# A decoder trunk on eight cores: attention loads in parts, reordered query rotation, and 1/sqrt by Ln and Exp

### Which function is being tuned?

```python
def layer_norm(x, g, b):
    mu = jnp.mean(x, -1, keepdims=True)
    var = jnp.mean(jnp.square(x - mu), -1, keepdims=True)
    return (x - mu) * lax.rsqrt(var + 1e-5) * g + b

def post_norm(x, y, gate, g, b):
    return layer_norm(ALPHA * x + (1 + gate) * y, g, b)

def dilated_mixer(h, positions, k_ctx, v_ctx, w_q, w_out, is_prompt):
    q = rope((h @ w_q).reshape(B, T, 3 * 16, 64), positions)   # x1*cos - x2*sin, x2*cos + x1*sin
    for g, dil in enumerate((1, 4, 16)):                         # windows 128, 512, 2048
        # prompt: banded causal attention on every dil-th key; sample: 129 gathered keys of cache and new rows
        o, lse = dilated_group(q[:, :, g], k_ctx, v_ctx, dil, 128)
    w = softmax(stack(lses), axis=0)
    return einsum('gbth,gbthe->bthe', w, stack(outs)) @ w_out

# trunk, each layer:
y = swiglu(modulate(x, sh1, sc1), w_ffn1_up, w_ffn1_down);  x = post_norm(x, 0.5 * y, g1, ...)
y = mixer(modulate(x, sh2, sc2));                           x = post_norm(x, y, g2, ...)
y = swiglu(modulate(x, sh3, sc3), w_ffn2_up, w_ffn2_down);  x = post_norm(x, 0.5 * y, g3, ...)
```

### Which lines change?

- Query rotation: the sine product of the unit before now stands ahead of the cosine product of a unit. The sample units use small buffers of their own, and VectorE does their sums, not GpSimd. ScalarE's layer-norm work in this stage stands one unit later than VectorE's.
- Attention loads: the K and V of the next chunk are loaded in three parts, each behind a query load, where they were loaded at once ahead of it. The mask's load and half of the zeroing of the query tiles stand earlier.
- Sample steps: transpose and scores one set earlier, their Exp, masks and sums one set earlier, the value part where it was.
- Layer norm: 1/sqrt(v) is Exp(-0.5 Ln(v)), both on ScalarE; VectorE's reciprocal is gone.
- Output projection: the modulation for FFN 3 of the first two tiles is on VectorE, not ScalarE.

```diff
@@ layer norm
-        e.activation(out=rs, in_=va, func=AF.Sqrt, bias=EPSP, scale=1.0).then_inc(a_sd, 1)
+        e.activation(out=rs, in_=va, func=AF.Ln, bias=EPSP, scale=1.0).then_inc(a_sd, 1)
+        e.wait_ge(a_sd, L + 1)
+        e.activation(out=rs, in_=rs, func=AF.Exp, scale=-0.5).then_inc(a_rs, 1)
...
         e.tensor_tensor(out=va, in0=e2_ps, in1=va, op=ALU.subtract).then_inc(v_var, 1)
-        e.wait_ge(a_sd, L + 1)
-        e.reciprocal(out=rs, in_=rs).then_inc(v_rs, 1)
...
-        e.wait_ge(v_rs, LNT[li, lo] + 1)
+        e.wait_ge(a_rs, LNT[li, lo] + 1)
...
+    def dve_mod1(e, dst, lo, n, k, mod_t, sh_oc, sc_oc, li_before):
+        e.wait_ge(a_xn, xn_no(li_before, lo, k) + 1)
+        e.tensor_scalar(out=dst[:, k, :], in0=x[:, k, lo:lo + n], scalar1=mod_t[:, sc_oc + k, 0:1], scalar2=mod_t[:, sh_oc + k, 0:1],
+                        op0=ALU.mult, op1=ALU.add).then_inc(v_mod, 1)
...
@@ query projection
         for u, (c, g, lo, n) in enumerate(QU):
-            e.wait_ge(v_qt1, u + 1)
-            e.wait_ge(v_qt2, u + 1)
-            t1, t2 = q_t1[u % 2][:, 0:n], q_t2[u % 2][:, 0:n]
-            if u > NQ0:
-
-                e.wait_ge(g_qo, u)
+            if u == QN[5, 0, 1024]:
+
+                e.wait_ge(p_qp, QN[2, 2, T] + 1)
+                e.dma_start(out=t_msk, in_=msk_d).then_inc(d_msk, 16)
+                e.wait_ge(g_qo, QST[5, 0, 1024])
+                pool_att_init(e, 0)
+                e.wait_ge(g_init, 3)
             if lo < T:
                 i = QST[c, g, lo]
+                e.wait_ge(v_qt1, u + 1)
+                e.wait_ge(v_qt2, u + 1)
                 if i >= 4:
                     e.wait_ge(d_qst[i % 4], 16 * (i // 4))
-                e.tensor_tensor(out=q_st[i % 4], in0=t1, in1=t2, op=ALU.add).then_inc(g_qo, 1)
-            else:
-                if c == 0 and g == 0:
-                    e.wait_ge(g_init, 1)
-                for hh in range(2):
-                    r = slice(hh * 64, hh * 64 + 64)
-                    m = e.tensor_tensor(out=qbd[r, c, :, hh * 12 + g * 4:hh * 12 + g * 4 + 4], in0=split_last(t1[r], 4, 4), in1=split_last(t2[r], 4, 4), op=ALU.add)
-                m.then_inc(g_qo, 1)
-        e.wait_ge(g_qo, len(QU))
-        pool_att_init(e)
+                e.tensor_tensor(out=q_st[i % 4], in0=q_t1[i % 2], in1=q_t2[i % 2], op=ALU.add).then_inc(g_qo, 1)
+        e.wait_ge(g_qo, 96)
+        pool_att_init(e, 1)
...
-            if u % 2 == 1 and left:
+            if u % 2 == 0 and u > 0 and left:
                 li, lo_, n_, c_ = left.pop(0)
                 act_ln_x(e, li, lo_, n_, c_)
...
-            dve_q_t1(e, u)
             if u > 0:
                 dve_q_t2(e, u - 1)
+            dve_q_t1(e, u)
...
+    def q_t(u, i):
+        c, g, lo, n = QU[u]
+        return (q_t1, q_t2)[i][QST[c, g, lo] % 2] if lo < T else qs_t[:, i, :]
+
     def dve_q_t1(e, u):
-        n = QU[u][3]
+        c, g, lo, n = QU[u]
         e.wait_ge(a_qxb, u + 1)
-        if u >= 2:
-            e.wait_ge(g_qo, u - 1)
-        e.tensor_tensor(out=q_t1[u % 2][:, 0:n], in0=bank(QBANK[u % 3], n), in1=q_cs(u, 0), op=ALU.mult).then_inc(v_qt1, 1)
+        if lo < T and QST[c, g, lo] >= 2:
+            e.wait_ge(g_qo, QST[c, g, lo] - 1)
+        elif lo >= T and u > NQ0 + 2:
+            e.wait_ge(v_qs, 2 * (c * 3 + g))
+        e.tensor_tensor(out=q_t(u, 0), in0=bank(QBANK[u % 3], n), in1=q_cs(u, 0), op=ALU.mult).then_inc(v_qt1, 1)
     def dve_q_t2(e, u):
-        n = QU[u][3]
+        c, g, lo, n = QU[u]
         e.wait_ge(p_qsw, u + 1)
-        e.tensor_tensor(out=q_t2[u % 2][:, 0:n], in0=bank(u % 2, n), in1=q_cs(u, 1), op=ALU.mult).then_inc(v_qt2, 1)
+        e.tensor_tensor(out=q_t(u, 1), in0=bank(u % 2, n), in1=q_cs(u, 1), op=ALU.mult).then_inc(v_qt2, 1)
+        if lo >= T:
+
+            e.wait_ge(v_qt1, u + 1)
+            e.wait_ge(v_qt2, u + 1)
+            if c == 0 and g == 0:
+                e.wait_ge(g_init, 1)
+            for hh in range(2):
+                r = slice(hh * 64, hh * 64 + 64)
+                e.tensor_tensor(out=qbd[r, c, :, hh * 12 + g * 4:hh * 12 + g * 4 + 4], in0=split_last(qs_t[r, 0, :], 4, 4), in1=split_last(qs_t[r, 1, :], 4, 4), op=ALU.add).then_inc(v_qs, 1)
 
...
     def att_step(st):
         return st // 8, st // 2 % 4, st % 2
-    def pool_att_init(e):
-
-        e.wait_ge(v_qt2, NQ0)
-        e.memset(t_qz[0][0][64:128], 0.0).then_inc(g_init, 1)
-        e.memset(t_qz[0][1][0:64], 0.0).then_inc(g_init, 1)
-        e.wait_ge(p_qp, len(QU))
-        e.memset(t_qz[1][0][64:128], 0.0).then_inc(g_init, 1)
-        e.memset(t_qz[1][1][0:64], 0.0).then_inc(g_init, 1)
+    def pool_att_init(e, par):
+
+        if par == 0:
+            e.wait_ge(v_qt1, NQ0)
+            e.wait_ge(v_qt2, NQ0)
+        else:
+            e.wait_ge(p_qsw, len(QU))
+        e.memset(t_qz[par][0][64:128], 0.0).then_inc(g_init, 1)
+        e.memset(t_qz[par][1][0:64], 0.0).then_inc(g_init, 1)
...
@@ attention
-    def sp_kvload(e, c):
+    def sp_kvload(e, c, part):
+
         vt = t_v[c % 2]
-        e.dma_start(out=t_kt[c % 2], in_=kscr[c]).then_inc(d_kt[c % 2], 16)
         o = int(vscr.offset) + c * 192
-        e.dma_start(out=vt[:, 0, :, :], in_=bass.AP(vscr.tensor, o, [[1536, 128], [128 * 1536, 16], [1, 192]])).then_inc(d_vpm[c % 2], 16)
-        for r in range(4):
-            src = bass.AP(vscr.tensor, o + r * 1536, [[4 * 1536, 128], [512 * 1536, 4], [1, 192]])
-            e.dma_start(out=vt[:, 1, r * 4:(r + 1) * 4, :], in_=src).then_inc(d_vpm[c % 2], 16)
-        e.dma_start(out=vt[:, 2, :, :], in_=bass.AP(vscr.tensor, o, [[16 * 1536, 128], [1536, 16], [1, 192]])).then_inc(d_vpm[c % 2], 16)
+        if part == 0:
+            e.dma_start(out=t_kt[c % 2], in_=kscr[c]).then_inc(d_kt[c % 2], 16)
+            e.dma_start(out=vt[:, 0, :, :], in_=bass.AP(vscr.tensor, o, [[1536, 128], [128 * 1536, 16], [1, 192]])).then_inc(d_vpm[c % 2], 16)
+        elif part == 1:
+            for r in range(4):
+                src = bass.AP(vscr.tensor, o + r * 1536, [[4 * 1536, 128], [512 * 1536, 4], [1, 192]])
+                e.dma_start(out=vt[:, 1, r * 4:(r + 1) * 4, :], in_=src).then_inc(d_vpm[c % 2], 16)
+        else:
+            e.dma_start(out=vt[:, 2, :, :], in_=bass.AP(vscr.tensor, o, [[16 * 1536, 128], [1536, 16], [1, 192]])).then_inc(d_vpm[c % 2], 16)
     def sp_qload(e, i):
         c, w = i // 4, i % 4
...
     def sp_att_first(e):
         e.wait_ge(a_xn, xn_no(3, T, KC - 1) + 1)
-        sp_kvload(e, 0)
+        e.wait_ge(v_qt1, NQ0)
         e.wait_ge(v_qt2, NQ0)
+        for part in range(3):
+            sp_kvload(e, 0, part)
         sp_qload(e, 0)
         for hh in range(2):
             src = bass.AP(vscr.tensor, int(vscr.offset) + T * 1536 + hh * 128, [[1536, 16], [192, KC], [1, 64]])
             e.dma_start(out=c_vn[:, :, hh * 64:hh * 64 + 64], in_=src).then_inc(d_vn, 16)
     def sp_att(e):
-        e.wait_ge(p_qp, len(QU))
-        e.wait_ge(g_init, 5)
-        sp_kvload(e, 1)
+        e.wait_ge(p_qsw, len(QU))
         for i in range(1, 32):
             if i >= 2:
                 e.wait_ge(p_s, 6 * (i - 1))
             sp_qload(e, i)
-            if i % 4 == 0 and i // 4 < 7:
-                e.wait_ge(p_vv, 24 * (i // 4))
-                sp_kvload(e, i // 4 + 1)
-
-    def pool_msk(e):
-        e.wait_ge(p_qp, QN[3, 2, T] + 1)
-        e.dma_start(out=t_msk, in_=msk_d).then_inc(d_msk, 16)
+            if i % 4 > 0 and i // 4 < 7:
+                if i % 4 == 1 and i > 1:
+                    e.wait_ge(p_vv, 24 * (i // 4))
+                sp_kvload(e, i // 4 + 1, i % 4 - 1)
...
-                if m % 6 == 1:
+                if m % 6 == 0:
                     pe_smp_t(e, m // 6)
-                elif m % 6 == 3:
+                elif m % 6 == 2:
                     pe_smp_s(e, m // 6)
                 elif m % 6 == 5:
                     pe_smp_v(e, m // 6)
...
             i = st // 2
             e.wait_ge(d_qz[i % 2], 32 * (i // 2 + 1))
             if i < 2:
-                e.wait_ge(g_init, 5)
+                e.wait_ge(g_init, 3 + 2 * i)
         if n >= 2:
             e.wait_ge(a_p, n - 1)
         Q = t_qz[st // 2 % 2][hh]
...
                     e.wait_ge(p_vv, n - 3)
                 lo, hi = att_cols(st, j)
                 e.activation(out=t_P[n % 4][:, lo:hi], in_=slot(n, lo, hi), func=AF.Exp, scale=0.125).then_inc(a_p, 1)
-            if n % 6 == 0 and n > 0:
-                act_smp(e, n // 6 - 1)
+            if n % 6 == 5:
+                act_smp(e, n // 6)
             if n % 3 == 1 and n >= 4:
                 act_att_n(e, (n - 4) // 3)
...
                 dve_att_m(e, n)
             if n % 3 == 2 and n >= 5:
                 dve_att_n(e, (n - 5) // 3)
-            if n % 6 == 2 and n < NSET:
+            if n % 6 == 3 and n < NSET:
                 dve_smp_k(e, n // 6)
-            if n % 6 == 0 and n > 0:
-                dve_smp_m(e, n // 6 - 1)
+            if n % 6 == 5:
+                dve_smp_m(e, n // 6)
```

(26 more changed lines are left out.)

### Where does the old version spend its time?

How to read it: one execution, slowest core, us unless ns; L and a number is a source line. 1 busy time by engine, 2 the same in 40 slices (tenths; PEclk the granted TensorE clock), 3 DMA queues, 4 the chain that set the end, 5 groups by cost and what they waited for, 6 DMA issues and landing times.

```text
span 4435.2 us, 58495 instructions; the slowest of 8 cores (4400.1 to 4435.2 us)
## 1 busy us (share of the span) xinstructions
PE 3191.2 (72%) x20768; PEld 1609.9 (36%) x20768; DVE 1380.8 (31%) x2428; ACT 1426.8 (32%) x2406; POOL 408.0 (9%) x616
## 2 busy tenths in 40 slices
PE   0498995655554698994568989856756668798993
PEld 0243442322222243441223434422335655343441
DVE  0022314333333212214232132155433445622313
ACT  0113214344344322215223231332134555523212
POOL 0000000000000000000100000023432111000000
PEclk9999997787777799997789999989876778899997
DMA  9743334231322343336964434331245553153332
GB/s 196 128 83 54 63 68 75 38 57 19 57 38 57 72 74 60 67 61 119 182 163 96 71 58 76 58 77 39 67 84 109 112 113 65 19 85 54 62 62 96
DMA packets 187337, 347.89 MB, mean 78 GB/s; under 512 B 63872, under 2 KB 133760, under 8 KB 182960
## 3 DMA queue, kind: packets, MB, share of 16 engines
q0 software_dynamic: 98160, 241.92, 33.4%
q1 hardware_dynamic: 88896, 102.24, 7.6%
HBM read 534.90 MB, written 51.10 MB: 132 GB/s over the span
## 4 chain that ended last, share of the span: by engine, by line
PE 54%; DVE 12%; issue 10%; ACT 10%; DMA 7%; SPq 3%; POOL 2%; another core or an unknown queue 1%; DVEq 0%; ACTq 0%; POOLq 0%
PE psF L716 13%; PE psF L698 13%; PE psF L703 12%; DMA k_wada<-w_ada 3%; DVE f_t L538 2%; DMA wada<-w_ada 2%; POOL q_st L1320 2%; PE psF L912 2%; DVE f_t L536 2%; PE psF L1560 2%; ACT f_h L555 1%; ACT x L548 1%; DVE q_t L1425 1%; SPq L1467 1%
## 5 line engine op out<-in xcount | busy, mean ns | idle before, releaser
L698 PE MATMUL psF<-f_h,f_wup 128*128 128x512 bf16 (+1 forms) x3520 | 715.0, 343 | 101.1 <-ACT f_sa L765 41.0
L703 PE MATMUL psF<-f_h,f_wup 128*128 128x512 bf16 (+1 forms) x3520 | 704.3, 340 | 1.7 <-DVE f_g L808 0.7
L716 PE MATMUL psF<-f_g,f_wdn 128*128 128x512 bf16 (+1 forms) x3520 | 645.9, 337 | 8.5 <-DVE f_g L808 8.5
L808 DVE TENSOR_TENSOR f_g<-psF,f_sa 128x512 bf16<-128x512 f32 (+1 forms) x440 | 252.8, 587 | 982.0 <-PE psF L703 846.0
L765 ACT ACTIVATE f_sa<-psF 128x512 f32<-128x512 f32 (+1 forms) x440 | 224.3, 511 | 826.2 <-PE psF L698 826.1
L698 PEld LDWEIGHTS psF<-f_h,f_wup 128*128 128x128 bf16 x3520 | 302.7, 98 | 447.5 <-issue 124.7
L703 PEld LDWEIGHTS psF<-f_h,f_wup 128*128 128x128 bf16 x3520 | 302.7, 98 | 344.8 <-issue 18.5
L716 PEld LDWEIGHTS psF<-f_g,f_wdn 128*128 128x128 bf16 x3520 | 295.2, 97 | 345.5 <-issue 11.2
L490 DVE SCALAR_TENSOR_TENSOR x<-psF,mods,x 128x512 f32<-128x512 f32 x192 | 143.8, 749 | 698.1 <-PE psF L716 613.9
L506 ACT ACTIVATE f_z<-x 128x512 bf16<-128x512 f32 (+1 forms) x200 | 108.5, 542 | 580.4 <-DVE x L490 572.6
L1560 PE MATMUL psF<-t_qz,t_kt 128*128 128x32 bf16 (+2 forms) x1776 | 170.1, 243 | 100.1 <-DMA t_qz<-qscr 87.7
(11 more groups left out here) (206 smaller groups left out, 3593.5 us busy)
## 6 DMA issues: line engine op xcount, KB each, us to landing
f_wup<-w_up POOLq DMA_DIRECT2D x176, 512.0 KB, 5.2
f_wdn<-w_dn POOLq DMA_DIRECT2D x64, 704.0 KB, 7.2
wada<-w_ada POOLq DMA_DIRECT2D x8, 2304.0 KB, 25.7
k_wada<-w_ada POOLq DMA_DIRECT2D x24, 768.0 KB, 16.4
qscr<-q_st SPq DMA_DIRECT2D x96, 128.0 KB, 1.7
t_v<-vscr SPq DMA_DIRECT2D x16, 768.0 KB, 10.5
t_qz<-qscr SPq DMA_DIRECT2D x64, 192.0 KB, 4.9
g_w<-w_in_v POOLq DMA_DIRECT2D x5, 2048.0 KB, 15.8
```

What stands on the lines that cost most here:

```text
L698: m = e.matmul(pa, lhsT=wt[:, 0, k, :], rhs=f_h[:, k, lo - h0:lo - h0 + n], start=(k == 0), stop=(k == KC - 1))
L703: m = e.matmul(pu, lhsT=wt[:, 1, k, :], rhs=f_h[:, k, lo - h0:lo - h0 + n], start=(k == 0), stop=(k == KC - 1))
L716: m = e.matmul(Y, lhsT=f_wdn[w % 2][:, kk, :], rhs=f_g[:, kk, lo - h0:lo - h0 + n], start=(kk == 0), stop=(kk == NJ - 1))
L808: e.tensor_tensor(out=f_g[:, j, lo - h0:lo - h0 + n], in0=bank(2 + u % 2, n), in1=f_sa[u % 2][:, 0:n], op=ALU.mult).then_inc(v_g, 1)
```

### How long did it take before?

| | |
|---|---|
| time, median of 3 runs | 4429.75 us (4426.06 to 4708.81) |
| the profiled execution's own time | 4436.75 us |
| its span, slowest core (5) | 4435.2 us |
| spans of the eight cores | 4400.1 to 4435.2 us |
| granted TensorE clock, mean of each core | 0.872 to 0.880 |
| busy: TensorE matmul / weight loads | 3191.2 us (72%) / 1609.9 us (36%) |
| busy: VectorE / ScalarE / GpSimd | 1380.8 / 1426.8 / 408.0 us (31%, 32%, 9%) |
| chain of work that ended last | TensorE 54%, VectorE 12%, issue 10%, ScalarE 10%, DMA 7%, SyncE's queue 3%, GpSimd 2% |

### What happened to the run time?

Change in run time: -5.5%.

| | before | after |
|---|---|---|
| median, runs of one comparison | 4427.9 us | 4185.1 us |
| ratio, with its 95% interval | | 0.9454 [0.9433, 0.9475] |
| profiled execution: time / span of the slowest core | 4436.75 / 4435.2 us | 4187.32 / 4185.8 us |
| granted TensorE clock, mean of each core | 0.872 to 0.880 | 0.889 to 0.893 |
| busy: TensorE matmul | 3191.2 us | 3155.3 us |

A forecast was written before the change was run, and what follows sets the result against it. TensorE was taken as the bound from query projection to last FFN, gains being its lost waits: 70 + 65 + 35 + 10 + 20 = 200, 4430 - 200 = 4230; allowing for waits reappearing, 4245 us, between 4165 and 4330.

The forecast's parts named there:

- 70 from the query rotation: Query rotation: sine product first and GpSimd only on prompt units cut TensorE's 114 us of swap-matmul waits by 70.
- 65 loads: Attention: K and V loads in parts, queries first, take back 65 of 87.7 us in seven query-load waits.
- 35 sample steps: Attention: one more set in between nearly removes 48.0 us of waits for the sample's probabilities; 35 us gained.
- 10 start: Start of attention: earlier zeroing of the query tiles and earlier mask load give about 10 us.
- 20 from layer norm and modulation: Layer norms: ScalarE Exp replacing VectorE's 2.7 us reciprocal gives about 15 us on the path; modulation on VectorE about 5.
- its slower case: Attention and rotation: 21 query loads late by 8 us lose 168, rotation gains nothing, sample steps await transposes; about 4440 us.
- The strongest counter-case: Query rotation: GpSimd's sums hold up VectorE's products, like a 1566 ns layer-norm product against 0.69 us; rotation gains nothing.

### Why the prediction held, and which terms were off

The forecast was 185 us less (4430 to 4245), by a sum of 200: 70 from the query rotation, 110 from attention (65 loads, 35 sample steps, 10 start), 20 from layer norm and modulation. The kernel went from 4428 to 4185 us. The main cause is the query projection, 136 us of the 249 by which the spans differ: 71 us in its first half from two changes of order, on VectorE and on ScalarE, and 43 us in its second half that go with separate buffers for the small units. Next come the K and V loads in parts, 81 us. The two largest errors, the rotation put too low and the sample steps too high, have opposite signs; that the sum came this near is in part luck.

**The rotation, 70 forecast, about 126 measured: mis-sized, by two omissions.** The mechanism named, a cosine product waiting for GpSimd with the sine product behind it, is real: with that order alone put back the kernel took 4227 us, 35 to 42 more. But the forecast supposed that layer-norm work on VectorE would go on keeping the early units slow. It did not look at where ScalarE stood. Before, ScalarE waited 5 to 6 us at its layer-norm instruction for VectorE's product of the same unit, with the copy that feeds TensorE queued behind it; a pair of such units took about 9 us. TensorE's waits in the first half were for ScalarE alone, 75 us of them. Standing one unit later, with the sine product first, it waits 2 us and a pair takes 4.66; TensorE's waits for ScalarE in that half are 18 us. With VectorE's order alone put back the first half of the projection took 152 us against 119; with ScalarE's place put back as well it took 190, and the kernel 4266 us. ScalarE's place alone was not run. The second omission is the buffers: the 16-column units used to take their turn in the two product buffers, so that a 512-column unit waited for a GpSimd sum just two units back. With the sums on GpSimd again but the buffers kept apart (and the two orders put back), the second half took 130 us against 183 before, and VectorE's cosine products waited 14.5 us for GpSimd in it, against 99.5 before. That it is the buffers is inferred from this wait; no run shares them again and keeps the rest. A further 10 us of that half are the zeroing of the query tiles ahead of attention, a term of its own in the forecast (10 us at the start), whose 10.2 us wait is gone.

**The clock was left out of the sum.** Only waits were counted. The same matmuls of the query projection took 243 us of TensorE's busy time before and 202 after, as the granted clock of the stage, a mean over its two levels of 1.2 and 2.4 GHz, rose from 0.87 to 0.98. In the trace of before, the eight matmuls that follow a 4.57 us wait took 3.23 us; eight took 1.89 us after, behind a wait of 0.60. The Trainium skill, TensorE: Matmul & The Clock Gate, Part 1: The HAM clock gate, tells of this gate: an array that is kept fed runs at the higher of the two clocks. The runs agree: about 96 us of waits went, the clock rose, and 40 us came on top; with both orders put back, the first half's clock was 0.85 again and its matmuls took 122 us, against 0.97 and 98 in the changed kernel.

**The loads in parts, 65 forecast, about 81: right, a little low.** The waits for query tiles fell from 87.7 us to 7.4. With the loads at once again they came back, 91.1 us in attention, and the kernel took 4272 us. The forecast held some 20 us back in case the parts delay the query loads that follow, and its slower case put 168 us on that. It did not happen: the one wait left ends at 3469 us, 52 us after the last K and V load was issued.

**The sample steps, 35 forecast, none measured: wrong.** The forecast read a wait of 48 us for the sums off TensorE's queue and took most of it as gain once the sums have more time, without a price for what the scores, which stand earlier too, would then wait for; its slower case named the transposes in passing. The scores now wait 56.8 us for VectorE's copy of the transposed keys, in the same 32 pieces. With the old places the kernel took 4181 us, no more than with the new, and its attention was 11 us shorter.

**Layer norm and modulation, 20 forecast: right in mechanism, low by some.** Behind attention the kernel became 21 us shorter, and with Sqrt and the reciprocal alone put back that stretch took 711 us again, against 688. In the output projection four reciprocals of 3.35 us hold VectorE while the next tile's residual waits: TensorE waits 34 us there for the input of the norm's sums with the reciprocals and 19 without. (The forecast's 2.7 us for a 512-column tile was a mean over four of these and one of 0.25 us on 16 columns.) The modulation moved to VectorE, 5 us of the forecast, has no part in it that shows. A further 16 us ahead of the query projection probably come from the same edit, as 14 of them went when it was put back, but kernels that share it differ by as much there. By the Trainium skill, ScalarE: Activation LUTs, Table sets: the hidden batching unit, Ln followed by Exp needs one table load, since one set holds both; the trace agrees: table loads (1283 ns each) stand ahead of 13 of the Ln instructions and of no Exp that follows them.

**The strongest counter-case, VectorE's rotation products held up by GpSimd's sums as a layer-norm product was: not so for these products.** After the change, two GpSimd sums in a row took 2.50 us, 1.25 each, while VectorE did cosine and sine products of 0.68 us beside them. The Trainium skill, SBUF — State Buffer, Who interferes with whom, says that a VectorE instruction with two SBUF inputs contends with a GpSimd instruction that reads SBUF, and one with a single SBUF input does not. The trace agrees on both sides: a rotation product reads one operand from PSUM, and the layer-norm product that reads two from SBUF took 1566 ns in this stage before, beside a sum, and 693 after, with none running.

**Two figures beside the sum.** The forecast has the query projection begin at about 2940 us; its first matmul stands at 2882, and counting from 2900 left 10 us of its waits out. The 4440 us of its slower case do not follow from its terms: 168 us lost, nothing from the rotation and the sample steps, and 95 us from the loads, the start and the norm make about 4503.

### What carries over to other kernels?

When a pipeline is reordered, follow every engine's queue for one period, the feeding one too: an instruction that waits in ScalarE's queue holds the copies behind it, and here that cost 38 us on top of the 33 of VectorE's own order. Before moving work away from a wait, ask what its next producer will be; a wait moved is not a wait saved. Price a stage that is full of waits by its matmuls at the higher clock as well, and let small units use buffers of their own, so that they do not use up the depth of the big ones.

### What did the runs show of the hardware?

How long a layer-norm product of VectorE with both operands in SBUF took depended on when it started. The second product of a layer norm's pair, on 512 columns, took 1566 ns before, when it started while a GpSimd sum ran, all 16 times in the first half of the query projection; the same product takes 693 ns after, where the order starts it with no sum running. Its neighbour ahead of it now meets the sums instead: 870 ns on 512 columns, where it took 682 before, and 711 ns on 16 columns, where it took 166. Groups of VectorE's instructions in the first half of the query projection, after (busy, mean ns | idle):

```profile
L540 DVE TENSOR_TENSOR f_t<-x,f_mu 128x512 f32<-128x512 f32 x16 | 13.9, 870 | 0.0
L542 DVE TENSOR_TENSOR f_t<-f_t,f_rs 128x512 f32<-128x512 f32 x16 | 11.1, 693 | 1.7
L540 DVE TENSOR_TENSOR f_t<-x,f_mus 128x16 f32<-128x16 f32 x7 | 5.0, 711 | 0.0
```

One of the seven small products and the sum beside it, after (start, length):

```profile
2962.62 1.27 POOL L1334 TENSOR_TENSOR q_st<-q_t 128x512 bf16<-128x512 f32 x1
...
2963.19 0.73 DVE L540 TENSOR_TENSOR f_t<-x,f_mus 128x16 f32<-128x16 f32 x1
```

The sum ends at 2963.89 us and the product at 2963.92. The rest of the sum is waited for: 0.73 us for 16 columns cannot be the product's own work, which took 0.17 us before. A rotation product, with one operand in PSUM, runs beside the sums at its usual length:

```profile
2910.86 2.50 POOL L1334 TENSOR_TENSOR q_st<-q_t 128x512 bf16<-128x512 f32 x2 [2.15 <-DVE q_t L1438]
...
2912.52 0.69 DVE L1433 TENSOR_TENSOR q_t<-psF,q_cs 128x512 f32<-128x512 f32 x1 [0.67 <-ACT q_xb L1394]
```
